# Both channel groups of the first up-projection slot, token block by token block

**Profile.** One profiled execution on the slowest core, in us unless ns is written; L12 is line 12 of the kernel. 1 busy time (PEld: TensorE's weight loads), 2 busy tenths in 40 slices (PEclk: granted clock), 3 DMA queues, 4 the chain that ended last, 5 costly groups with the idle time before them and its releaser, 6 DMA issues.

```text
span 3084.1 us, 43499 instructions; the slowest of 8 cores (3073.3 to 3084.1 us)
## 1 busy us (share of the span) xinstructions
PE 2749.5 (89%) x14336; PEld 1301.0 (42%) x14608; DVE 1593.3 (52%) x2515; ACT 1181.8 (38%) x2679; POOL 205.9 (7%) x270
## 2 busy tenths in 40 slices
PE   4999999899918998989995999999999299999997
PEld 2444454444513444544442434444444044443443
DVE  3656516566177652556623556435661866155652
ACT  2346512466115651336622245322551255123541
POOL 0000000000051000000000000000000500000000
PEclk9999999999969999999997999999999699999999
DMA  6423343332312333333335334334334133444343
GB/s 160 81 45 68 56 74 63 56 68 49 63 27 42 69 52 69 54 67 58 63 57 156 69 66 83 63 68 77 70 64 77 35 70 65 77 69 74 74 86 92
DMA packets 43483, 214.05 MB, mean 69 GB/s; under 512 B 5376, under 2 KB 7552, under 8 KB 29056
## 3 DMA queue, kind: packets, MB, share of 16 engines
q0 software_dynamic: 29664, 185.61, 33.9%
q1 hardware_dynamic: 13600, 25.64, 2.5%
HBM read 384.54 MB, written 12.29 MB: 129 GB/s over the span
## 4 chain that ended last, share of the span: by engine, by line
PE 67%; DVE 14%; ACT 10%; issue 6%; SPq 1%; DMA 1%; DVEq 0%; ACTq 0%; POOL 0%; POOLq 0%
PE PS L663 21%; PE PS L689 12%; PE PS L625 12%; PE PS L622 11%; PE PS L563 5%; ACT RB L637 4%; DVE RB L585 4%; DVE RB L587 4%; PE PS L738 2%; PE PS L796 2%; ACT RB L645 2%; PE PS L408 1%; DVE RB L826 1%; ACT RB L635 1%; DVE H L846 1%
## 5 line engine op out<-in xcount | busy, mean ns | idle before, releaser
L625 PE MATMUL PS<-H,WS 128*128 128x512 bf16 (+1 forms) x3502 | 1146.2, 348 | 25.8 <-DVE RA L647 19.3
L622 PE MATMUL PS<-H,WS 128*128 128x512 bf16 (+1 forms) x3401 | 1109.8, 348 | 30.6 <-ACT RS L517 14.0
L663 PE MATMUL PS<-RA,WS 128*128 128x512 bf16 (+1 forms) x3487 | 668.6, 348 | 13.1 <-ACT RB L637 9.9
L585 DVE SCALAR_TENSOR_TENSOR RB<-RB,PV 128x512 f32<-128x512 f32 x520 | 348.9, 671 | 452.5 <-ACT RB L637 444.3
L405 ACT ACTIVATE H<-X 128x512 bf16<-128x512 f32 x320 | 177.0, 564 | 880.8 <-DVE X L667 569.4
L625 PEld LDWEIGHTS PS<-H,WS 128*128 128x128 bf16 x3520 | 344.7, 98 | 385.1 <-issue 73.4
L622 PEld LDWEIGHTS PS<-H,WS 128*128 128x128 bf16 x3520 | 344.9, 98 | 374.7 <-issue 71.5
L663 PEld LDWEIGHTS PS<-RA,WS 128*128 128x128 bf16 x3520 | 316.9, 98 | 344.9 <-issue 14.8
L635 ACT COPY RB<-PS 128x512 f32<-128x512 f32 (+1 forms) x440 | 229.7, 522 | 575.8 <-DVE RB L587 280.6
L689 PE MATMUL PS<-H,WS 128*128 128x512 bf16 (+1 forms) x1888 | 360.9, 352 | 36.4 <-DMA WS<-wstream 23.0
L667 DVE TENSOR_TENSOR X<-PS,X 128x512 f32<-128x512 f32 x160 | 97.8, 612 | 552.3 <-PE PS L663 466.1
(11 more groups left out here) (75 smaller groups left out, 1160.7 us busy)
## 6 DMA issues: line engine op xcount, KB each, us to landing
WS<-wstream POOLq DMA_DIRECT2D x108, 1024.0 KB, 9.0
WS<-wstream POOLq DMA_DIRECT2D x64, 704.0 KB, 7.3
WS<-wstream POOLq DMA_DIRECT2D x32, 768.0 KB, 7.8
X<-xT SPq DMA_DIRECT2D x32, 256.0 KB, 7.6
yT<-X SPq DMA_DIRECT2D x32, 256.0 KB, 3.9
STF<-st_f SPq DMA_DIRECT2D x1, 1496.0 KB, 10.6
o_f<-STF SPq DMA_DIRECT2D x1, 1496.0 KB, 9.8
PBC<-pbc SPq DMA_DIRECT2D x1, 1024.0 KB, 15.9
```

What stands on the lines that cost most here:

```text
L585: P.op("dve", lambda e: e.scalar_tensor_tensor(out=b_, in0=g1, scalar=w1, in1=a_, op0=ALU.mult, op1=ALU.add), reads=[GB[gi], tab] + extra_ ...
L622: P.op("pe", lambda e, k=k, mm=mm, t0=t0, n=n, bg=bg, wv=wv: e.matmul(bg[:, 0:n], lhsT=wv[:, k, mm * 128:(mm + 1) * 128], rhs=H[:, k, t0:t ...
L625: P.op("pe", lambda e, k=k, mm=mm, t0=t0, n=n, ba=ba, wv=wv: e.matmul(ba[:, 0:n], lhsT=wv[:, k, 256 + mm * 128:256 + (mm + 1) * 128], rhs= ...
L663: P.op("pe", lambda e, m=m, t0=t0, n=n, bk=bk, wv=wv: e.matmul(bk[:, 0:n], lhsT=wv[:, m, :], rhs=INNER[:, m, t0:t0 + n], start=(m == 0), s ...
```

**Timings so far.**

| | before |
|---|---|
| time, median of 2 runs | 3082.57 us (3082.39 to 3082.76) |
| profiled execution, its own time | 3085.69 us |
| its span (slowest of 8 cores) | 3084.1 us |
| cores, shortest to longest span | 3073.3 to 3084.1 us |
| TensorE matmul busy | 2749.5 us, 89% |
| VectorE busy | 1593.3 us, 52% |
| ScalarE busy | 1181.8 us, 38% |
| granted TensorE clock, mean by core | 0.952 to 0.958 |

**Task.**

```python
D_MODEL, SEQ, DEPTH, D_FF = 1024, 2048, 4, 2816
def conv_ffn(h, prev, w_up, w_conv, b_conv, w_down):
    g, a = jnp.split(h @ w_up, 2, axis=-1)
    gc, new_prev = causal_dwconv3(g, prev, w_conv)
    return (jax.nn.silu(gc + b_conv) * a) @ w_down, new_prev
...
    h = rmsnorm(x, g_ffn[i])
    y, st = conv_ffn(h, ffn_prev[i], f_w_up[i], f_conv[i], f_conv_b[i], f_w_down[i])
    x = x + y
```

**Modification.** Only the first of the eleven slots (`q == 0`) is ordered anew: for each token block both groups are done together, their matmuls interleaved chunk by chunk of H, and then the ScalarE and VectorE work of the two groups. The state copies of both groups go ahead of and behind the slot. The other ten slots keep the old order, through the same helper with one group. Each group keeps its `G` buffer, and the banks rotate as before.

```diff
+            def unit(ws_v, wsb, ms, tbi, t0, n):
+                bks = []
+                for (m, mm, gi) in ms:
+                    bks.append((bank(), bank("long")))
+                for k in range(KC):
+                    for (m, mm, gi), ((bg, bgb), (ba, bab)) in zip(ms, bks):
+                        P.op("pe", lambda e, k=k, mm=mm, bg=bg: e.matmul(
+                            bg[:, 0:n], lhsT=ws_v[:, k, mm * 128:(mm + 1) * 128], rhs=H[:, k, t0:t0 + n],
+                            start=(k == 0), stop=(k == KC - 1)), reads=[wsb, HB[k][tbi]], writes=[bgb])
+                        P.op("pe", lambda e, k=k, mm=mm, ba=ba: e.matmul(
+                            ba[:, 0:n], lhsT=ws_v[:, k, 256 + mm * 128:256 + (mm + 1) * 128], rhs=H[:, k, t0:t0 + n],
+                            start=(k == 0), stop=(k == KC - 1)), reads=[wsb, HB[k][tbi]], writes=[bab])
+                for (m, mm, gi), ((bg, bgb), (ba, bab)) in zip(ms, bks):
...
+                    conv_tail(pi, tbi, t0, n, gi, w0, w1, ta, tab, tb_, tbb, CONST_READ)
+                    if tail[0] is not None:
+                        tail[0]()
...
+                    tail[0] = mk_tail
+
             for q in range(11):
                 ws, wsb = next_slot("f_up")
                 wv = ws[:, :].rearrange("p (k n) -> p k n", k=KC)
-                for mm in range(2):
-                    m = 2 * q + mm
-                    gi = gcount % 2
-                    gcount += 1
...
-                    halo_in(pi, gi, st_ap, stb)
...
-                    for (tbi, t0, n) in tblocks(pi):
...
-                    halo_out(pi, gi, st_ap, stb)
+                ms = [(2 * q + mm, mm, mm) for mm in range(2)]
+                if q == 0:
+                    for (m, mm, gi) in ms:
+                        halo_in(pi, gi, STF[:, i, m, :], STFB[i][m])
                     for (tbi, t0, n) in tblocks(pi):
+                        unit(wv, wsb, ms, tbi, t0, n)
+                    for (m, mm, gi) in ms:
+                        halo_out(pi, gi, STF[:, i, m, :], STFB[i][m])
+                else:
+                    for (m, mm, gi) in ms:
+                        halo_in(pi, gi, STF[:, i, m, :], STFB[i][m])
+                        for (tbi, t0, n) in tblocks(pi):
+                            unit(wv, wsb, [(m, mm, gi)], tbi, t0, n)
+                        halo_out(pi, gi, STF[:, i, m, :], STFB[i][m])
```

More of the change, by code:

```diff
@@ L603, in ffn, with mk_tail @@
         def ffn(pi, i):
-            gcount = 0
             tail = [None]
+            def unit(ws_v, wsb, ms, tbi, t0, n):
[11 more added lines that the diff above has]
+                for (m, mm, gi), ((bg, bgb), (ba, bab)) in zip(ms, bks):
+                    w0, w1, w2 = (pvc(PV_FC + i * 66 + k * 22 + m) for k in range(3))
+                    bcol = pvc(PV_FB + i * 22 + m)
+                    (ta, tab), (tb_, tbb) = ttpair()
+                    if t0 < TP:
+                        gdst = G[gi][:, 2 + t0:2 + t0 + n]
+                        gsrc = bg[:, 0:n]
+                    else:
+                        gdst = GS[gi][:, :, 2:10]
+                        gsrc = bg[:, 0:n].rearrange("p (s t) -> p s t", t=DSEQ)
+                    P.op("act", lambda e, gdst=gdst, gsrc=gsrc: e.copy(out=gdst, in_=gsrc),
+                         reads=[bgb], writes=[GB[gi]])
+                    P.op("act", lambda e, bg=bg, ta=ta, w2=w2, bcol=bcol: e.activation(
+                        out=ta[:, 0:n], in_=bg[:, 0:n], func=AF.Identity, bias=bcol, scale=w2),
+                        reads=[bgb] + CONST_READ, writes=[tab])
+                    conv_tail(pi, tbi, t0, n, gi, w0, w1, ta, tab, tb_, tbb, CONST_READ)
+                    if tail[0] is not None:
+                        tail[0]()
+                    def mk_tail(m=m, ta=ta, tab=tab, tb_=tb_, tbb=tbb, ba=ba, bab=bab):
+                        P.op("act", lambda e: e.activation(out=tb_[:, 0:n], in_=ta[:, 0:n], func=AF.Silu),
+                             reads=[tab], writes=[tbb])
+                        P.op("dve", lambda e: e.tensor_tensor(out=INNER[:, m, t0:t0 + n], in0=ba[:, 0:n],
+                                                              in1=tb_[:, 0:n], op=ALU.mult),
+                             reads=[bab, tbb], writes=[INB[m][tbi]])
+                    tail[0] = mk_tail
@@ L608, in ffn @@
                 wv = ws[:, :].rearrange("p (k n) -> p k n", k=KC)
-                for mm in range(2):
-                    m = 2 * q + mm
-                    gi = gcount % 2
-                    gcount += 1
-                    st_ap = STF[:, i, m, :]
-                    stb = STFB[i][m]
-                    halo_in(pi, gi, st_ap, stb)
-                    w0, w1, w2 = (pvc(PV_FC + i * 66 + k * 22 + m) for k in range(3))
-                    bcol = pvc(PV_FB + i * 22 + m)
-                    for (tbi, t0, n) in tblocks(pi):
[L619 to L650, removed]
-                    halo_out(pi, gi, st_ap, stb)
```

**After the run.** The kernel needs nearly the same time, 0.17% less.

The kernel became faster by a sixth of a per cent: the ratio of after to before is 0.9983, with a 95% interval of 0.9977 to 0.9989. 27 executions of after have a median of 3079.4 us, 29 of before 3084.0 us: 4.7 us, where 20 were forecast. (About a third of all executions, of either kernel, had one die at a lower granted clock and took 3.1 to 3.6 ms; they are left out of these medians and of the ratio.)

What follows compares the result with a forecast made beforehand. The prediction took TensorE's wait for VectorE's norms of H, at the start of eight feed-forward stages, as the time to win: 4 x 3.5 + 4 x 2.7 - 8 x 0.6 = 20 us, giving 3063 us, between 3051 and 3078.

Steps and rivals of the forecast that it cites:

- The mechanism: Start of feed-forward stages: four matmuls per chunk of H, 0.86 us, outlast VectorE's norm; second pass gains all 3.5 us.
- The clock: All eight feed-forward stages: slow matmuls now hit dense work, taking back 0.6 us per stage.
- 6.2 us of slack: First slot, first pass: takes 21.8 us where 15.6 would do; less a 3.5 us new wait, about 2.7 us gain.
- The new bank wait: First pass, before the 128-column block: about 3.5 us for PSUM banks VectorE frees late; the old 1.65 us wait goes.
- The forecast's case for a slower kernel: Small block held some 6 us in first pass, slow clock costing 3 us in all eight stages: about 3093 us.

**Why the prediction was wrong.**

The forecast was 20 us of gain, 3063 us; measured were about 5 us, 3079.4 us. The main cause: only the second pass gains (7.9 us over its four stages), and the first pass, from which 8.4 us were expected, loses 4.1 us. With the new order in the second pass alone the up-projections fell by 7.7 us and the kernel ran at 3077 us; with it in the first pass alone they rose by 4.7 us.

**The mechanism was right where TensorE waited for H.** The forecast held that four matmuls for each normed chunk of H keep TensorE at full pace. In the second pass the first slot took 17.09 us before, held by VectorE's norms, and 13.63 us after on every core whose clock stayed at full: a gain of 3.46 us, where 3.5 were forecast.

**The clock was undersized.** 0.6 us per stage were set off for half clock; in the second pass it took 1.5 us on average (15.1 us instead of 13.63). The lines below are granted clocks over the first slot, two stages of the second pass on core 0, first of before, then of after (window, length, busy by engine, granted clock, DMA, GB/s).

```profile
2455.50:2472.60 17.10, 15.96 (x63) 5.15 (x64) 14.24 (x21) 6.87 (x13) 0.00 (x0) 1.00 0.20 42
...
2818.90:2836.20 17.30, 16.67 (x64) 5.95 (x65) 14.36 (x22) 6.86 (x13) 0.00 (x0) 0.90 0.21 44
```

```profile
2460.20:2475.50 15.30, 15.28 (x64) 6.62 (x65) 13.33 (x20) 4.95 (x10) 0.00 (x0) 0.89 0.23 47
...
2821.00:2834.80 13.80, 13.75 (x64) 6.30 (x65) 13.01 (x20) 5.14 (x10) 0.00 (x0) 1.00 0.27 56
```

Before, the slot took 17.1 us at a granted clock of 1.00 and at 0.90 alike (the second window is drawn 0.2 us wider): the slow matmuls fell into time in which TensorE would have waited for H. After, the same stretch costs its full price, 15.3 against 13.6 us. A granted clock of 0.89 over 15.3 us is 3.4 us at half clock. By the Trainium skill's page "TensorE: Matmul & The Clock Gate", section "Terms", the penalty is about the throttled time times one minus the granted share, so an estimate of 1.7 us. The slot of after agrees: 15.31 less 13.63 is 1.7 us. The slot of before does not: there the same 3.4 us cost nothing.

**The step that failed most: one stage was taken for four.** The forecast read the first slot of the first stage, 21.8 us against 15.6 us of matmuls, and counted its 6.2 us of slack for all four stages of the first pass. The second and fourth took 18.3 and 17.4 us. There TensorE did not wait for H: it began 7.0 us late, because its first short bank still held the norm sums of the 128-column block, and by then H was ahead. TensorE's waits in the kernel before say so (line, whom it waited for, us in total, times, longest):

```profile
PE PS L622 <- ACT RS L517: 14.0, 2, 7.0
PE PS L622 <- DVE H L547: 11.3, 7, 2.0
```

Beside the waits for H, which come to 11.3 us in all, there are two of 7.0 us for the logarithm that ScalarE takes of those sums, and the forecast did not ask in which stages these lie. With the ring of banks moved on by one, the old order took 21.75 us there as well, and the change, which had cost these two stages 3.1 and 2.5 us, then saved 1.8 and 1.4 us. Of the 16.2 us between the 20 us forecast and the 3.8 us that the eight stages gained, 9.8 lie in these two stages, 2.7 in the first and third, and 3.7 in the second pass.

**The new bank wait was foreseen, and the clock behind it was not.** Four long banks hold the values of both groups of both large blocks, and the small block needs a fifth and a sixth. 3.5 us were forecast. On the core with the longest span the first stage waited 2.32 and 2.33 us, 4.65 in sum, of which about 1 us is VectorE waiting for ScalarE; the other three stages waited 3.0 to 3.1 us in sum, with slow matmuls ahead of the wait that took up a part of the time. What the forecast left out is the clock behind this wait. On six of the eight cores TensorE ran the small matmuls of the first stage at half pace, on the slowest of them for 3 us at a granted clock of 0.52, and the slot took 21.7 to 22.0 us; on the two cores whose slow stretch fell elsewhere it took 20.6 us, so the clock cost about 1.4 us. The mean is 21.61 us, just about the 21.75 that the wait for H made before. In the second and fourth stage the bank wait stood against nothing, and in the second the slow clock came on top of it on six cores.

That this wait ate the gain is shown by taking it away: with the value result of the small block in the bank of its gate, the first slots of the first pass fell by 15.6 us in sum and the kernel ran at about 3071 us. The first and third stage were then 3.0 and 3.2 us shorter than in the kernel before; the second and fourth still gained nothing. The bank wait is not all of it: 6.7 of these 15.6 us came back in the later slots, where TensorE waits for VectorE's multiply. In the first pass a slot takes 16.3 us in its steady part, against 15.6 us of matmuls. One such slot of the kernel before (columns as above):

```profile
261.29:277.58 16.29, 15.82 (x96) 7.83 (x97) 10.23 (x18) 10.01 (x27) 0.53 (x1) 1.00 0.36 66
```

VectorE and ScalarE are busy for only 10.2 and 10.0 us of it, but they wait for each other, 1.25 and 1.6 us at a time, and TensorE waits for the banks that come free at the end of this chain. So part of what TensorE saves early is only waited for later. The forecast had no term for that.

The forecast's case for a slower kernel, a bank wait of 6 us and 3 us of slow clock in all eight stages, was put at 3093 us; its own terms give 3092. It did not come: the slow clock cost about 1.5 us per stage in the second pass, not 3.

What stays open is what decides where the low stretch of the clock falls: cores of one execution differ by up to 2.8 us in the same slot (13.63 to 16.45 us). It was not tried to move it.

**What to carry to other kernels.**

Before an effect seen in one stage is multiplied by the number of stages, look at what ended the wait at the start of each of them: a ring of buffers can stand differently in each, and hide one wait behind another. An order that feeds one engine more densely also asks for more banks at once, and their release hangs on the slowest engine behind; count the banks against the order in which that engine frees them. Slow-clock time that costs nothing while the engine waits anyway becomes visible once the wait is gone, so take it into the sum at full price.

**What the runs showed of the hardware.**

Two pauses of 2.3 us, after 13.8 us of matmuls at full pace, were followed by 3 us at a granted clock of 0.52 on the slowest core, and by a like stretch on five others; where the pauses were taken away, 32 such matmuls ran in 1.95 us on a core whose clock stayed at full. Half clock did not lengthen a slot in which TensorE waited for another engine: 17.09 us, on all eight cores and in all four stages of the second pass of the kernel before, with between 0 and 3.4 us of half clock in the slot. Once the wait was gone, 3.4 us of half clock made the slot 15.31 us instead of 13.63. ScalarE's first Silu of a stage stood behind a table load of 1.28 us.
